# Roots spread at other places of the x phase, lo parts on VectorE, and another order of the cores' programs

**Profiler page.** The page is one execution under the profiler, slowest core; times in us unless marked ns, Lnnn a source line. Parts: engine busy times, 40 slices in busy tenths (PEclk is TensorE's granted clock), DMA queues, the critical chain, the costliest instruction groups (busy, mean ns, idle before and its releaser), DMA issues.

```text
span 668.1 us, 10799 instructions; the slowest of 8 cores (621.5 to 668.1 us)
## 1 busy us (share of the span) xinstructions
PE 633.8 (95%) x4546; PEld 589.7 (88%) x4546; DVE 295.3 (44%) x474; ACT 200.7 (30%) x311; POOL 179.7 (27%) x170
## 2 busy tenths in 40 slices
PE   2989998999999999999999999999999999999992
PEld 1779896897999987999987999999999999999991
DVE  3677444534223214222314242375776547554532
ACT  5715305213101103101103110265443546534320
POOL 0000007333220303230212310112067990033420
PEclk9999999999999999999999999998999999998997
DMA  8730013001100101100101100384544655666502
GB/s 240 207 127 1 0 62 129 0 5 61 64 1 1 64 1 64 64 1 1 64 0 64 64 1 1 111 295 163 178 163 138 186 189 156 188 183 197 190 1 68
DMA packets 22899, 61.70 MB, mean 92 GB/s; under 512 B 2226, under 2 KB 7346, under 8 KB 22834
## 3 DMA queue, kind: packets, MB, share of 16 engines
q1 hardware_dynamic: 22258, 60.31, 28.3%
q10 hardware_dynamic: 576, 0.52, 0.2%
HBM read 59.78 MB, written 1.05 MB: 91 GB/s over the span
## 4 chain that ended last, share of the span: by engine, by line
PE 84%; POOL 6%; DVE 3%; issue 3%; DMA 1%; ACT 1%; SPq 0%; POOLq 0%; DVEq 0%; ACTq 0%
PE bank L1251 17%; PE bank L1253 17%; PE bank L1252 17%; PE bank L1241 8%; PE bank L1240 8%; PE bank L1242 8%; PE bank L1317 4%; PE bank L1292 4%; PE bank L1300 2%; DMA first_x_raw<-xT 1%; POOL core_m L938 1%; POOL core_yb L944 1%; POOL core_yb_r L991 1%; POOL core_u L982 1%; POOL core_u_r L986 1%
## 5 line engine op out<-in xcount | busy, mean ns | idle before, releaser
L1251 PE MATMUL bank<-first_x,first_w_hi 128*128 128x256 f32 (+1 forms) x512 | 174.9, 342 | 13.7 <-DVE first_w_lo L705 12.3
L1253 PE MATMUL bank<-first_x,first_w_lo 128*128 128x256 f32 (+1 forms) x512 | 166.5, 325 | 0.0
L1252 PE MATMUL bank<-first_x,first_w_hi 128*128 128x256 f32 (+1 forms) x512 | 166.4, 325 | 0.0
L1240 PE MATMUL bank<-first_w_hi,first_x 128*128 128x256 f32 x448 | 133.4, 298 | 0.0
L1241 PE MATMUL bank<-first_w_lo,first_x 128*128 128x256 f32 x448 | 126.7, 283 | 0.0
L1242 PE MATMUL bank<-first_w_hi,first_x 128*128 128x256 f32 x448 | 126.7, 283 | 0.0
L1251 PEld LDWEIGHTS bank<-first_x,first_w_hi 128*128 128x128 f32 x512 | 98.1, 192 | 24.2 <-DVE first_w_lo L705 12.3
L1252 PEld LDWEIGHTS bank<-first_x,first_w_hi 128*128 128x128 f32 x512 | 98.1, 192 | 9.5 <-issue 2.9
L1253 PEld LDWEIGHTS bank<-first_x,first_w_lo 128*128 128x128 f32 x512 | 97.9, 191 | 8.0
L836 ACT ACTIVATE core_a<-bank 128x512 f32<-128x512 f32 (+2 forms) x40 | 19.7, 492 | 255.1 <-PE bank L1292 253.6
L1241 PEld LDWEIGHTS bank<-first_w_lo,first_x 128*128 128x128 f32 x448 | 85.8, 192 | 3.7 <-issue 3.6
(11 more groups left out here) (147 smaller groups left out, 986.2 us busy)
## 6 DMA issues: line engine op xcount, KB each, us to landing
first_raw<-w_all SPq DMA_DIRECT2D x56, 512.0 KB, 3.8
core_raw<-w_all SPq DMA_DIRECT2D x36, 512.0 KB, 3.8
core_x_raw<-xT SPq DMA_DIRECT2D x8, 512.0 KB, 7.5
first_x_raw<-xT SPq DMA_DIRECT2D x4, 512.0 KB, 10.1
first_raw<-w_first SPq DMA_DIRECT2D x4, 512.0 KB, 11.2
core_x_raw<-xT SPq DMA_DIRECT2D x4, 256.0 KB, 3.0
core_o<-xT SPq DMA_DIRECT2D x8, 128.0 KB, 4.0
core_w_s<-w_s SPq DMA_DIRECT2D x1, 512.0 KB, 7.9
```

Source lines behind the costliest of these rows:

```text
L1240: pe.matmul(by_tile(out), x_hi, hi, start=start, stop=False)
L1251: pe.matmul(place, w_hi, hi, start=start, stop=False)
L1252: pe.matmul(place, w_hi, lo, start=False, stop=False)
L1253: ins = pe.matmul(place, w_lo, hi, start=False, stop=stop)
```

**Old kernel.**

| what | value |
|---|---|
| median of 3 runs | 673.21 us (670.04 to 674.13) |
| the profiled execution | 669.81 us; span of its slowest core (core 2) 668.1 us |
| spans of cores 0 to 7 | 664.0, 630.4, 668.1, 647.5, 650.9, 629.3, 621.5, 653.5 us |
| granted TensorE clock, cores 0 to 7 | 0.947, 0.952, 0.984, 0.983, 0.975, 0.979, 0.983, 0.989 |
| core 2, busy share | TensorE 95%, VectorE 44%, ScalarE 30%, GpSimd 27% |
| core 2, 480 to 515 us | TensorE 35.00 of 35 us, VectorE 25.76, ScalarE 16.18, GpSimd 20.13 |
| core 2, 515 to 550 us | TensorE 35.00 of 35 us, VectorE 17.38, ScalarE 16.61, GpSimd 33.85 |
| core 2, ScalarE's table load ahead of its first sigmoid | starts at 108.55 us, takes 1.28 us |

**Computes.**

```
h = rms_norm(x, norm_in)                       # x: 2048 x 1024, float32
u, va, za, q, k, v, zb, ga, gb = split(h @ w_in)   # nine blocks of 1024 columns
va = rms_norm(gelu(va), norm_v)
ya = gelu(u) * (tril(w_s) @ va + b_s) * silu(za)   # in chunks of 128 positions, 8 groups
# stick-breaking attention, 8 heads of 128, strictly causal:
#   A[t,s] = sigmoid(z_ts) * prod_{s<j<t} (1 - sigmoid(z_tj)),  z = q k / sqrt(128)
yb = (A @ v) * silu(zb)
m  = sigmoid(ga) * (ya @ w_o_gmlp) + sigmoid(gb) * (yb @ w_o_sb)
out = rms_norm(x + m @ w_out, norm_final)
```

**Patch.** On cores that make the values of two heads at once, the first run's spread of the roots comes behind the value jobs of tiles 0 to 3 and its x pieces 1 to 3 come later; in the other runs the spread comes ahead of the second value job. The early dummy activation of ScalarE is a sigmoid where it was a copy. The add that makes m (event "pb") and the lo parts of yb and m go from GpSimd to VectorE. The programs lie in the order 7, 0, 1, 3, 4, 5, 6, 2, where they lay in the order 0 to 7. (One buffer's name changes too.)

```diff
+PROGRAM_ORDER = [7, 0, 1, 3, 4, 5, 6, 2]
...
 # x_phase
-                ev += v[0] + x[0] + [("root", t)] + splits + v[1] + x[1] + scaled + read[0] + read[1]
-                for i in range(2, len(tiles)):
+                ev += v[0] + x[0] + [("root", t)] + splits
+                if t == 0:
+                    ev += v[1] + v[2] + v[3] + scaled + x[1] + read[0] + read[1] + read[2] + x[2] + read[3]
+                else:
+                    ev += scaled + v[1] + x[1] + read[0] + read[1]
+                for i in range(2, len(tiles) if t else 0):
                     ev += v[i] + x[i] + read[i]
-                for i in range(len(tiles), PARTS):
+                for i in range(len(tiles) if t else 3, PARTS):
                     ev += x[i]
...
 # gpsimd_program, after
-        elif kind == "pb":
-            pool.wait_ge(s.job_read, j + 1)
-            pool.tensor_tensor(slot["m"][:, i], slot["mh"][:, i], slot["o"][:, i], ALU.add).then_inc(s.merged, 1)
...
 # gpsimd_program
-        elif e[0] == "yb" and plan.split_own:
-            i = e[1]
-            pool.wait_ge(s.yb_hi_done, i + 1)
-            pool.tensor_tensor(m.slot_r["yb"][:, i], slot["yb"][:, i], m.slot_r["va"][:, i].bitcast(F32), ALU.subtract)\
-                .then_inc(s.yb_lo_done, 1)
-        elif e[0] == "m" and plan.split_own:
-            i = e[1]
-            pool.wait_ge(s.m_hi_done, i + 1)
-            pool.tensor_tensor(m.slot_r["m"][:, i], slot["m"][:, i], m.slot_r["mh"][:, i].bitcast(F32), ALU.subtract)\
-                .then_inc(s.m_lo_done, 1)
...
 # vector_program, evacuate
+        if kind == "pb":
+            dve.wait_ge(s.job_read, j + 1)
+            dve.tensor_tensor(slot["m"][:, i], slot["mh"][:, i], slot["o"][:, i], ALU.add).then_inc(s.merged, 1)
...
 # vector_program
+        elif e[0] == "yb" and plan.split_own:
+            i = e[1]
+            dve.wait_ge(s.yb_hi_done, i + 1)
+            dve.tensor_tensor(m.slot_r["yb"][:, i], slot["yb"][:, i], m.slot_r["va"][:, i].bitcast(F32), ALU.subtract)\
+                .then_inc(s.yb_lo_done, 1)
+        elif e[0] == "m" and plan.split_own:
+            i = e[1]
+            dve.wait_ge(s.m_hi_done, i + 1)
+            dve.tensor_tensor(m.slot_r["m"][:, i], slot["m"][:, i], m.slot_r["mh"][:, i].bitcast(F32), ALU.subtract)\
+                .then_inc(s.m_lo_done, 1)
...
 # hybrid_block, choose
-            for plan, m in zip(plans, views):
+            for number in PROGRAM_ORDER:
+                plan, m = plans[number], views[number]
...
 # hybrid_block, scalar
-            act.activation(warm[:, 0:1], warm[:, 1:2], ACT.Copy)
+            act.activation(warm[:, 0:1], warm[:, 1:2], ACT.Sigmoid)
```

More of the change, by code:

```diff
@@ L490, in words @@
             place, = {plan.at[place or name] for plan in plans}
-            return nc.alloc_sbuf_tensor_at(f"first_{name}", [P, count], dt, offset=base + 4 * place)[:, :]
+            return nc.alloc_sbuf_tensor_at(f"first_{name}" + ("_r" if dt == F32R else ""), [P, count], dt, offset=base + 4 * place)[:, :]
         by_k, tiles = "p (s k c) -> p s k c", CW // P
```

**Predicted.** TensorE of core 2 was taken to bound the kernel: 673.2 - 7.7 (four waits) - 0.5 (table load) + 1.6 (new waits) + 1.8 (given back) - 1.0 (last branch) = 667.4 us, range 661 to 673.

**Outcome.** New time over old: 1.0062, so slower.

The changed kernel took 675.26 us (median of 16 runs, 669.06 to 681.26) beside 672.08 us for the kernel before on the same chip: 1.0062 of its time, 95% interval 1.0037 to 1.0088, 0.6% slower. In a later comparison, on the chip that the record numbers 9, it took 668.3 us beside 669.36 us: 0.9982, 0.9954 to 1.0011, no difference. In some executions the cores of one die are granted a lower clock than in the others and take longer; the ratios and the medians of spans leave these out and the medians of the time do not, so a ratio is not quite the quotient of two medians. The predicted gain is missing in both comparisons.

A forecast was written before the change was run, and what follows sets the result against it.

The forecast's parts named there:

- Core 2 sets the end: Whole kernel: TensorE of core 2 bounds it with the longest span, 668.1 us; the other cores stand 4 us and more below.
- The 1.7 us wait on core_mh, the read-out of the ga bank, leaves, since GpSimd is relieved: Core 2: VectorE waits 1.7 us for gates of busy GpSimd; with yb's lo parts gone from GpSimd this wait leaves.
- counter-case: VectorE waits for ScalarE's hi parts behind GpSimd's late gates: eight waits, 10.4 us, about 678 us; over 1% slower 0.07.
- The first spread's 3.3 us wait leaves; 1.8 and 1.6 us come back: Core 2's x phase: value jobs ahead remove 3.3 us; later runs wait 1.6 us, VectorE's later lo parts give back 1.8.
- The 1.4 us wait on core_k leaves: End of core 2's x phase: the last run's spread precedes a value job, keys are read earlier, the 1.4 us leave.
- The last branch gets about 1 us shorter: End of the kernel: the moved program may shorten the last branch by about 1 us, which no row shows.
- The 1.3 us wait on core_m_r leaves, and sigmoid's table load with 0.5 us: Core 2: shorter VectorE work removes 1.3 us; sigmoid's 1.28 us table load leaves a chain, of which some 0.5 was waited.

**Why the prediction was wrong.**

The main cause: **the change loaded core 7, which the prediction left without a price, by 13.9 us, and most by yb's lo parts, which on VectorE stand behind ScalarE's hi parts and hold up the reading out of zb; core 2 won only 2.0 us.** Core 7 had lain 15.5 us below core 2, and the change used up that margin: in the later comparison (chip 9) core 7 went from 651.5 to 665.4 us and core 2 from 667.0 to 665.0 us. Made alone in the kernel before, yb's lo parts on VectorE raised core 7 by 8.4 us, also on chip 9; the spreads' new places raised it by 3.1 and the new order of the programs by 2.4 us, both on another chip (8). That these add up to 13.9 is in part luck: with yb's lo parts put back on GpSimd the changed kernel's core 7 came 5.9 us lower, not 8.4. On core 2 the order of the programs won 5.9 us, and the spreads and yb's lo parts, each alone, cost 2.6 and 3.0 us of span; of the 2.6 its x phase shows nothing. What m's add and lo parts and the table load are worth no run isolated.

- **"Core 2 sets the end."** This step failed first. All terms were read on core 2, and none on core 7, which lay some 15 us lower. Core 7, with three query tiles, paid for yb's lo parts, for the spreads and for the loss of the last place in the instruction stream.
- **"The 1.7 us wait on core_mh, the read-out of the ga bank, leaves, since GpSimd is relieved."** It left almost wholly (0.4 us) on core 2, but a wait of 2.9 to 3.4 us on core_m, the read-out of the zb banks, came in its stead. The prediction named this as its counter-case, at some 10 us and a small chance: VectorE, in order, waits for ScalarE's hi parts behind GpSimd's late gates. Its first half came, as 8.4 us on core 7 and 3.0 on core 2. The late gates were only the beginning: the first hi part waited for a gate, and 2.0 of core 7's 8.2 us of TensorE waits follow it. At every later one the gate was long done, and the hi part stood behind ScalarE's sigmoid of the tile that VectorE had just read out, twice behind ya's hi part too. With yb's lo parts back on GpSimd the changed kernel took 0.9964 of the time before; with them on VectorE three jobs later, when all gates were done, 0.9916, but 4.7 us of waits stayed.
- **"The first spread's 3.3 us wait leaves; 1.8 and 1.6 us come back."** On core 2 the wait left and the later runs paid 1.7 us in waits, as forecast; by the traces its x phase got 0.7 us shorter with the spreads' new places alone. Core 7 was the miss: its first spread had no wait at all to be saved, so it had only the cost. Up to its second sum of squares it took 27.26 us in place of 24.13, with new waits of 1.6 us for the keys' read-out and 0.6 us for x's lo parts, which VectorE does behind the later spread.
- **"The 1.4 us wait on core_k leaves."** It moved, 1.6 us, to the second run, which now begins right behind a spread, before VectorE has read out the keys whose bank it needs. The spreads alone took 1.0029 of the time before.
- **"The last branch gets about 1 us shorter."** The term was four times too small on core 2, and it had a second side: the tail from VectorE's last instruction to the end fell from 6.5 to 2.2 us on core 2 and rose from 2.4 to 7.0 us on core 7. The order alone took 0.9897: of the parts run alone it was the only one with a gain.
- **"The 1.3 us wait on core_m_r leaves, and sigmoid's table load with 0.5 us."** The wait on core_m_r left. The table load of 1.28 us ahead of the first sigmoid is gone from the trace, but TensorE's wait for the first scans was 2.5 us in place of 1.8, so nothing was seen to come of it.

The 668.3 us on chip 9 lie near the forecast of 667.4 us by chance: the kernel before took 669.36 us there.

What stays open: in the first comparison the changed kernel's core 7 had 45 us of its records at a granted clock of 0.81, the one profile of the kernel before 17 us; on chip 9 neither that core nor core 2 had any. This goes with 1.0062 on the one and 0.9982 on the other, but why the changed kernel was granted less there was not tried. Open too is where the 2.6 us of core 2's span with the spreads' new places lie. That the later waits for yb's hi parts are ScalarE's order is read from the trace; no run changed that order.

**What to carry to other kernels.**

When every core has a program of its own, read the margin of the next slowest cores with the same care as the slowest one's waits, and price each part of the change on each of them. Work moved to an idle engine that runs in order is not free because the engine is idle: what counts is whether its inputs are there when its turn comes, since everything behind it waits too. Ask this of every engine in the chain: putting the work later in the list cured the late gate here, but not the wait for ScalarE, which did its own share of the tile just read out first. If many programs lie in one instruction stream, try the slowest core's last; here that took 4.4 us off its end.

**What the runs showed of the hardware.**

The place of a core's program cost 4.3 to 4.5 us at its end. In the last 8 us of core 7's span after the change the DMA queues (packets, MB, share) show instruction loads:

```profile
q14 instruction: 5, 0.04, 2.1%
q8 instruction: 1, 0.02, 0.7%
```

In the last 8 us of core 2, whose program lay last, there were none, and the same holds with the order alone changed; in the kernel before it was the other way round, five packets on core 2 and none on core 7. The Trainium skill, page "Runtime: NRT & Kernel Launch", section "Instruction fetch mechanics", says that a taken branch whose target lies outside the two pages at hand has to bring the page in by DMA before execution goes on. The six packets on core 7 and none on core 2 agree. How the time divides among the engines no run here shows.

On core 7 VectorE's subtraction of a weight took 1.22 us behind 490 us, where GpSimd was idle, and 4.46 us where it began at 476.75 us, just after a GpSimd subtraction that ran from 476.37 to 480.12 us: it ended 1.09 us after that one. The Trainium skill, page "SBUF — State Buffer", section "SBUF: two separate sides", says that GpSimd and a VectorE instruction with two inputs in SBUF share a port pair, which the one that starts first holds to its end. This trace agrees: VectorE's subtraction took 3.2 us longer than alone. Work on one of the two engines here also lengthened what the other did beside it.

TensorE's granted clock fell to its lower level, 0.50 (1.2 GHz), at core 7's new stalls:

```profile
482.00:484.00 2.00, 2.00 (x8) 2.00 (x7) 1.32 (x2) 1.59 (x3) 1.55 (x2) 0.50 0.00 0
```

TensorE had waited 3.9 us until 481.35 us, and the records have the level of 0.50 from 480 to 486 us. With yb's lo parts on VectorE alone the clock fell twice in this stage, for some 3.4 us each, once behind a wait of 2.0 us and once behind one of 3.8 us. Two such stretches at half the clock cost an estimated 3.4 us; with the 4.4 us by which the waits grew (6.8 in place of 2.4 us) that makes 7.8 of the 8.4 us on core 7. A wait there cost more than its own length.
